# Output product and FFN of a streaming encoder layer as one unrolled sequence, with FFN weight scales taken per pair of column blocks

## The chip, the cores and the metric

The kernel runs on 1 core of a Trainium2 chip. The metric is the time of one execution on the device, in microseconds (us). TensorE (PE; its weight loads PEld) multiplies, VectorE (DVE), ScalarE (ACT) and GpSimd (POOL) do the rest, and SyncE (SP) issues all DMAs. TensorE's clock has two levels, 1.2 and 2.4 GHz; the profile calls the granted share 0.50 or 1.00.

## The reference

One layer of a hybrid encoder on 2048 prompt rows and 64 sample rows of width 1024 (and 16 meta rows that only give keys and values): projection, windowed and differential attention, and then

```python
h = x + concat(a, d) @ w_out                       # w_out 1024 x 1024
n = rms_norm(h, norm_ffn_g)
y = h + (silu(n @ w_gate) * (n @ w_up)) @ w_down   # w_gate, w_up 1024 x 2816, w_down 2816 x 1024
y = rms_norm(y, final_norm_g)
```

All data are float32. The kernel writes each factor as the sum of two float16 numbers, hi and lo, and forms three products for each (hi hi, hi lo, lo hi), so every matrix needs a scale, a power of two, that brings its largest element into range.

## The kernel before

The work goes in phases: `phase_weights_in` loads and splits `w_in`; `phase_project` projects 17 tiles of 128 rows (16 of the prompt, one of sample and meta rows); `phase_window` and `phase_differential` are the attention; `phase_scales` finds the scales of the remaining weights and splits `w_out`; `phase_output` and `phase_ffn` are the stages of the formula above. Each phase is a block in which every engine has its own program, synchronised by semaphores; blocks end with a barrier of all engines.

**The scan.** The scales of `w_gate`, `w_up` and `w_down` need their maxima. `phase_project` finds them beside its matmuls: SyncE loads each row tile's share of the three matrices (line 336, 704 KB each) into one of two buffers `w_scan`, and VectorE reduces it (line 418). `phase_scales` then takes the maximum over the partitions with one GpSimd all-reduce (line 1555) and VectorE works out all scales in a chain in which every instruction waits for the one before (lines 1558 to 1593, helpers on lines 106 to 121). ScalarE may write the high halves of `w_out` (line 1604) when the `w_out` part of the chain is done; VectorE writes the low halves (line 1596) when the whole chain is.

**The output product.** For a tile, ScalarE and VectorE split the attention's result (`mix_hi`, `mix_lo`, lines 1725 and 1671), TensorE transposes both halves (line 1775) into PSUM, ScalarE and VectorE copy them out, and TensorE forms two products of 24 matmuls each (lines 1794 to 1796). VectorE adds them to `x` (lines 1686 and 1688), ScalarE squares the row, GpSimd forms the reciprocal root (lines 1657 to 1662), ScalarE and VectorE write the normed row in two halves (lines 1743 and 1692), and TensorE transposes it (line 1784) for the FFN, one tile behind. TensorE's order in a tile i: first product, transposes of tile i+1, second product, transposes of the norm of tile i-1. Two buffers each hold the mix tile and the `x` tile.

**The FFN.** The 2816 columns are 11 pairs of blocks of 128. For each pair, TensorE multiplies six stretches t of 352 tokens by the gate and up columns of both blocks f (`gate_up`, 48 matmuls, lines 2022 to 2024); ScalarE applies silu (line 1984), VectorE multiplies (line 1915), and both split the result (lines 1988 and 1921). Then come 34 down products of six matmuls (17 row tiles, two halves; lines 2032 to 2034), which go to four PSUM banks in turn; VectorE adds each to the residual rows (line 1927). A product may start when the add that empties its bank is done:

```python
for j in range(2):
    for n in range(2):
        pe.wait_ge(h_ok, YS * i + 4 * k + (2 * j + n - 2))
        down(i, 2 * k + j, n, 2 * j + n, P)
```

Beside the down products ScalarE and VectorE split the next pair's gate and up weights (lines 1973 and 1903, eight chunks), and SyncE loads the pair after it. The first pair's weights are loaded and split ahead of the first matmul, after the barrier. The loops over row tiles, pairs and stretches are hardware loops (`Fori`). In the last pair VectorE also scales the finished rows and SyncE stores them.

## Time and profile before

| what | us |
|---|---|
| median of 3 runs | 3062.81 (3059.93 to 3063.81) |
| the profiled execution, its own time | 3064.61 |
| its span, first to last instruction | 3062.8 |
| TensorE busy in the span | 2747.4 (90%) |
| VectorE, ScalarE, GpSimd busy | 1555.3, 1156.2, 374.5 |
| mean granted TensorE clock | 0.942 |

A row of a timeline gives an instruction's start, its duration, engine, line, operation, what it writes and reads, and in brackets how long its engine was idle before it and whose work ended that. Matmuls are pipelined: their starts tell the pace, and their durations overlap.

### The profile page before, as it was taken

To read this page: it belongs to the slowest core of one execution; us is meant where nothing else is said; L and a number is where in the kernel's file an instruction comes from. 1 tells how busy PE (TensorE), PEld (TensorE's weight loads), DVE (VectorE), ACT (ScalarE), POOL (GpSimd) and SP (SyncE) were. 2 spreads that over 40 slices of the span, in tenths; PEclk is the share of its full clock that TensorE was granted. 3 is DMA by queue.
4 is the path that set the end of the run, shared out by engine and by line. 5 is a ranking of instruction groups with operands and counts; after the bars stand their busy time and mean duration, and the time that the engine had idled before them with its cause. 6 is when DMAs were issued, how large, how long until landed. Compare 5 with 4: busy or idle time off the path is not lost. (4 is left out here: it accounts for less than half of the span.)

```text
span 3062.8 us, 54590 instructions
## 1 busy us (share of the span) xinstructions
PE 2747.4 (90%) x20536; PEld 1698.7 (55%) x20536; DVE 1555.3 (51%) x2976; ACT 1156.2 (38%) x1995; POOL 374.5 (12%) x465
## 2 busy tenths in 40 slices
PE   0999998377689999958988999999999999999998
PEld 0666665244466677734545565555656556565564
DVE  6555554476679988744542414334142342424326
ACT  2344444466568888853432111211112111121113
POOL 0122221100014555530000000000000000000001
PEclk9999999576669999989998999999999999999999
DMA  4344443111141100122212011010100101011002
GB/s 176 113 164 161 160 164 124 51 47 44 45 81 36 33 9 22 36 76 95 91 49 74 0 41 34 7 41 0 41 12 29 41 0 41 0 41 41 0 14 113
DMA packets 137938, 179.91 MB, mean 59 GB/s; under 512 B 60658, under 2 KB 100562, under 8 KB 136818
## 3 DMA queue, kind: packets, MB, share of 16 engines
q1 hardware_dynamic: 137842, 178.61, 18.0%
q8 instruction: 62, 1.02, 0.1%
q14 instruction: 34, 0.28, 0.0%
HBM read 133.92 MB, written 42.17 MB: 57 GB/s over the span
## 5 line engine op out<-in xcount | busy, mean ns | idle before, releaser
L1984 ACT ACTIVATE silu<-gate_ps,scales 128x352 f32<-128x352 f32 x132 | 73.3, 556 | 1141.2 <-PE up_ps L2024 1141.2
L1915 DVE SCALAR_TENSOR_TENSOR act<-up_ps,scales,silu 128x352 f32<-128x352 f32 x132 | 77.1, 584 | 779.3 <-ACT silu L1984 779.3
L2022 PE MATMUL gate_ps<-ffn_inT_hi,gate_hi 128*128 x1056 | 331.3, 314 | 15.4 <-DVE up_lo L1903 15.4
L1927 DVE SCALAR_TENSOR_TENSOR residual_rows<-down_ps,scales,residual_rows 128x512 f32<-128x512 f32 (+1 forms) x374 | 278.8, 748 | 118.4 <-PE down_ps L2034 117.4
L2024 PE MATMUL gate_ps<-ffn_inT_hi,gate_lo 128*128 x1056 | 331.1, 314 | 0.0
L2023 PE MATMUL gate_ps<-ffn_inT_lo,gate_hi 128*128 x1056 | 331.1, 314 | 0.0
L2024 PE MATMUL up_ps<-ffn_inT_hi,up_lo 128*128 x1056 | 330.0, 313 | 0.0
L2023 PE MATMUL up_ps<-ffn_inT_lo,up_hi 128*128 x1056 | 330.0, 313 | 0.0
L2022 PE MATMUL up_ps<-ffn_inT_hi,up_hi 128*128 x1056 | 330.0, 313 | 0.0
L2032 PE MATMUL down_ps<-down_hi,act_hi 128*128 128x512 f16 (+1 forms) x748 | 283.8, 379 | 0.0
L2033 PE MATMUL down_ps<-down_lo,act_hi 128*128 128x512 f16 (+1 forms) x748 | 283.5, 379 | 0.0
L2034 PE MATMUL down_ps<-down_hi,act_lo 128*128 128x512 f16 (+1 forms) x748 | 283.5, 379 | 0.0
L604 PE MATMUL z_ps<-w_in_hi,normT_hi 128*128 128x384 f16 x816 | 267.0, 327 | 2.1 <-ACT normT_hi L488 1.1
L605 PE MATMUL z_ps<-w_in_lo,normT_hi 128*128 128x384 f16 x816 | 266.8, 327 | 0.0
L606 PE MATMUL z_ps<-w_in_hi,normT_lo 128*128 128x384 f16 x816 | 266.7, 327 | 0.0
L1328 DVE TENSOR_REDUCE drow_max_parts<-dmax_ps 128x1 f32<-128x512 f32 (+3 forms) x328 | 182.4, 577 | 49.6 <-PE dmax_ps L1453 46.9
L1430 ACT ACTIVATE dp_hi_full<-ds_ps,scales 128x512 f16<-128x512 f32 (+2 forms) x272 | 175.1, 644 | 44.6 <-PE do_ps L1501 26.3
L1287 POOL TENSOR_TENSOR dp_lo_full<-dp_full,dp_hi_full 128x512 f16<-128x512 f32 x144 | 169.9, 1190 | 147.0 <-ACT dp_full L1430 146.4
L1501 PE MATMUL do_ps<-keys_values,dp_lo_full 128*128 128x129 f16 x976 | 182.1, 222 | 0.0
L1500 PE MATMUL do_ps<-keys_values,dp_hi_full 128*128 128x129 f16 x976 | 181.9, 222 | 0.0
L1499 PE MATMUL do_ps<-keys_values,dp_hi_full 128*128 128x129 f16 x976 | 181.8, 222 | 0.0
L1894 POOL TENSOR_TENSOR final_stats<-final_stats 128x1 f32<-128x1 f32 x17 | 4.2, 249 | 1437.5 <-ACT gate_hi L2007 1437.5
(271 smaller groups left out, 5651.1 us busy)
## 6 DMA issues: line engine op xcount, KB each, us to landing
w_scan<-in_w_gate SPq DMA_DIRECT2D x16, 704.0 KB, 6.8
w_scan<-in_w_up SPq DMA_DIRECT2D x16, 704.0 KB, 8.1
w_scan<-in_w_down SPq DMA_DIRECT2D x16, 704.0 KB, 4.0
gate<-in_w_gate SPq DMA_DIRECT2D x22, 512.0 KB, 6.0
up<-in_w_up SPq DMA_DIRECT2D x22, 512.0 KB, 7.3
down<-in_w_down SPq DMA_DIRECT2D x22, 512.0 KB, 3.3
keys_values<-in_w_in SPq DMA_DIRECT2D x8, 1152.0 KB, 15.2
x_tile<-in_x SPq DMA_DIRECT2D x17, 512.0 KB, 3.4
```

Of the source, the lines that this page charges most:

```text
L604: nc.tensor.matmul(out, xh, WH[:, kc, c], start=kc == 0, stop=False)
L605: nc.tensor.matmul(out, xh, WL[:, kc, c], start=False, stop=False)
L606: last = nc.tensor.matmul(out, xl, WH[:, kc, c], start=False, stop=kc == KC - 1)
L1328: last = nc.vector.tensor_reduce(out[:, 0, :], MB[p.bank][rows, a:b], AX.X, ALU.max)
L1501: last = nc.tensor.matmul(out, pl, vt(VH, t, gr.h, r), start=False, stop=u.k == plan.last[gr.index, u.c], skip_group_check=True)
L1927: nc.vector.scalar_tensor_tensor(H[0:rows, at:at + 512], YP[(2 * t + n) % 4][0:rows, :], SC[0:rows, S_YI:S_YI + 1], H[0:rows, at:at + 512] ...
L2022: nc.tensor.matmul(out, FH[w][:, k, c], nh, start=k == 0, stop=False)
L2023: nc.tensor.matmul(out, FH[w][:, k, c], nl, start=False, stop=False)
L2024: last = nc.tensor.matmul(out, FL[w][:, k, c], nh, start=False, stop=k == KC - 1)
L2032: nc.tensor.matmul(out, ah, DH[:, f, c], start=f == 0, stop=False)
L2033: nc.tensor.matmul(out, ah, DL[:, f, c], start=False, stop=False)
L2034: last = nc.tensor.matmul(out, al, DH[:, f, c], start=False, stop=f == 1)
```

## The change

The scan and its buffers leave the projection; a cleared tile `CT` takes the place of one of them for the cached rows. `phase_scales` keeps the scales of `w_out` alone. `phase_output` and `phase_ffn` become `phase_output_ffn`, one block without a loop instruction: every tile and every pair is written out. The FFN's buffers lie over those of the output product (`F`, `FH`, `FL` over the mix tiles, `AH` to `AF` over `w_out`), and its gate and up PSUM banks are those of the transposes. The mix tile has one buffer, and `x` is loaded straight into the residual rows.

The scales of a pair's gate and up weights come from two VectorE reductions over the loaded weights (`max_gate_up`, 2048 columns each), a GpSimd all-reduce and a chain of 17 small VectorE instructions (`gate_up_scales`); those of the down weights from two reductions of 1024 columns (`max_down`), an all-reduce and a chain of 11 (`down_scales`). For the first pair they stand after output tiles 8, 9 and 12 and in the first stretches; for the next pair i+1 in the program of pair i: gate and up maxima after stretches 3 and 4, down maxima after stretch 5, the gate and up scales before the first add of the down stage, the down scales after row tile 5. The first pair's weights are loaded behind tile 4 and split in the last tile's step. In the first pair the last tile's norm is transposed between the two blocks f of the first stretch.

```diff
-        WS = [g.sb(f"w_scan{n}", [P, WCH], f32, ctx) for n in range(2)]
+        CT = g.sb("cached_tile", [P, D], f32, ctx)
...
-                    for w in range(3):
-                        n = (b + w) % 2
-                        at, used = reg(i * WCH), reg(3 * i + w - 1)
-                        if not (first and w == 0):
-                            sp.wait_ge(scanned, used)
-                        sp.dma_start(WS[n][:, :], scan[w][:, bass.ds(at, WCH)]).then_inc(ws_in[n], 16)
...
+                nc.gpsimd.memset(CT[:, :], 0.0).then_inc(ones_ok, 1)
+                pool.wait_ge(ones_ok, 6)
...
-                def scan_max(i, b, w):
-                    n = (b + w) % 2
-
-                    dve.wait_ge(ws_in[n], scan_count(i, b, w) * 16)
-                    nc.vector.tensor_reduce(MW[:, bass.ds(i * 3 + w, 1)], WS[n][:, :], AX.X, ALU.max,
-                                            apply_absolute_value=True).then_inc(scanned, 1)
...
-                        if k < 3 and not last:
-                            scan_max(i, b, k)
...
-                link(nc.vector.tensor_reduce(MA[:, 1:2], mw[:, :, 0:2], AX.XY, ALU.max))
-                link(nc.vector.tensor_reduce(MA[:, 2:3], mw[:, :, 2:3], AX.XY, ALU.max))
-                nc.vector.tensor_reduce(MA[:, 3:4], GF[:, :], AX.X, ALU.max, apply_absolute_value=True).then_inc(local, 1)
+                nc.vector.tensor_reduce(MA[:, 1:2], GF[:, :], AX.X, ALU.max, apply_absolute_value=True).then_inc(local, 1)
...
+                link(nc.vector.tensor_copy(col(S_EG), EX[:, 1:2]))
...
-                link(nc.vector.tensor_tensor(col(S_F3), E_g, E_gu, ALU.add))
-                pow2(nc, link, col(S_G), col(S_F4), col(S_T), TI[:, 0:1], col(S_F3), -1.0, 393.0)
...
-                link(nc.vector.tensor_scalar(GF[:, :], GF[:, :], col(S_G), None, ALU.mult))
...
+def phase_output_ffn(g, WOR, U, H, N2, GF):
...
+        M = view(U, b1, 2048, f32)
+        SH, SL = U[:, b1 + 2048:b1 + 3072], U[:, b1 + 3072:b1 + 4096]
...
+        YP = [YO[0][0], YO[0][1], YO[1][0], YO[1][1]]
+        GP = [[T[:, :].bitcast(f32) for T in TT] for TT in (TM, TN)]
...
+                def load_tile(i):
+                    if i:
+                        sp.wait_ge(ml_ok, i)
+                    sp.dma_start(M, g.mix[i * P:(i + 1) * P, :]).then_inc(m_in, 16)
+                    sp.dma_start(hrow(i), dram["x"][i * P:(i + 1) * P, :]).then_inc(x_in, 16)
...
+                for i in range(NTT):
+                    load_tile(i)
+                    if i == 4:
+                        load_gate_up(0)
...
+                def max_gate_up(i):
+                    pool.wait_ge(gu_max, i + 1)
+                    nc.gpsimd.partition_all_reduce(ME[:, 0:2], ML[:, 0:2], P, RMAX).then_inc(gu_all, 1)
...
+                for i in range(NTT):
+                    rstd(i)
+                    if i == 10:
+                        max_gate_up(0)
+                max_down(0)
+                for i in range(1, PAIRS):
+                    max_gate_up(i)
+                    max_down(i)
...
+                def max_gate_up(i, w):
+                    dve.wait_ge(gu_in[w], 16 * (i + 1))
+                    if w == 0 and i:
+                        dve.wait_ge(gu_sc, i)
+                    last = nc.vector.tensor_reduce(ML[:, w:w + 1], F[w].rearrange("p k n -> p (k n)"), AX.X, ALU.max,
+                                                   apply_absolute_value=True)
+                    if w == 1:
+                        last.then_inc(gu_max, 1)
+
+                def max_down(i):
+                    if i:
+                        dve.wait_ge(d_sc, i)
+                    for f in range(2):
+                        dve.wait_ge(d_in[f], 16 * (i + 1))
+                        last = nc.vector.tensor_reduce(ML[:, 2 + f:3 + f], DW[f], AX.X, ALU.max, apply_absolute_value=True)
+                    last.then_inc(d_max, 1)
...
+                def clamped(out, src_f, mult, add):
+                    link(nc.vector.tensor_scalar(out, src_f, float(mult), float(add), ALU.mult, ALU.add))
+                    link(nc.vector.tensor_scalar(out, out, 1.0, 254.0, ALU.max, ALU.min))
+
+                def top_exponent(out, a):
+                    link(nc.vector.tensor_tensor(out, ME[:, a:a + 1], ME[:, a + 1:a + 2], ALU.max))
+                    exponent(nc, link, out, FI[:, 0:1], out)
+                    link(nc.vector.tensor_scalar(out, out, 30.0, 220.0, ALU.max, ALU.min))
...
+                def gate_up_scales(i):
+                    dve.wait_ge(gu_all, i + 1)
+                    top_exponent(fe(6), 0)
+                    link(nc.vector.tensor_tensor(fe(6), fe(6), col(S_EG), ALU.add))
+                    clamped(fe(F_G), fe(6), -1.0, 393.0)
+                    clamped(fe(F_GI), fe(F_G), -1.0, 246.0)
+                    clamped(fe(F_ACT), fe(6), -2.0, 626.0)
+                    link(nc.vector.tensor_tensor(fe(7), fe(F_GI), fe(F_ACT), ALU.add))
+                    clamped(fe(F_CU), fe(7), 1.0, -127.0)
+                    link(nc.vector.tensor_copy(FI[:, 0:4], FE[:, 0:4]))
+                    link(nc.vector.tensor_scalar(PS[:, i, 0:4].bitcast(i32), FI[:, 0:4], 23, None, ALU.arith_shift_left))
+                    nc.vector.tensor_scalar(GS[i % 2][:, :], GF[:, :], ps(i, F_G), None, ALU.mult).then_inc(gu_sc, 1)
...
+                def down_scales(i):
+                    dve.wait_ge(d_all, i + 1)
+                    top_exponent(fe(8), 2)
+                    clamped(fe(F_D), fe(8), -1.0, 266.0)
+                    link(nc.vector.tensor_tensor(fe(9), fe(F_D), fe(F_ACT), ALU.add))
+                    clamped(fe(F_YI), fe(9), -1.0, 381.0)
+                    link(nc.vector.tensor_copy(FI[:, 4:6], FE[:, 4:6]))
+                    nc.vector.tensor_scalar(PS[:, i, 4:6].bitcast(i32), FI[:, 4:6], 23, None, ALU.arith_shift_left).then_inc(d_sc, 1)
...
+                mix_lo(0)
+                mixT_lo_out(0)
+                for i in range(NTT):
+                    if i < NT:
+                        mix_lo(i + 1)
+                    if i:
+                        norm_lo(i - 1)
+                    if i == NT:
+                        for k in range(5):
+                            split_lo(0, k)
+                    residual(i, 0)
+                    if i < NT:
+                        mixT_lo_out(i + 1)
+                    if i == NT:
+                        for k in range(5, KC):
+                            split_lo(0, k)
+                        n2_lo_out(i - 1)
+                    residual(i, 1)
+                    if 0 < i < NT:
+                        n2_lo_out(i - 1)
+                    if i in (8, 9):
+                        max_gate_up(0, i - 8)
+                    if i == 12:
+                        gate_up_scales(0)
+                norm_lo(NT)
+                n2_lo_out(NT)
+                for i in range(PAIRS):
+                    last = i == PAIRS - 1
                     for t in range(TB):
...
+                        for f in range(2):
+                            act_mul(i, t, f)
+                        for f in range(2):
+                            act_lo(i, t, f)
+                        if i == 0 and t == 0:
+                            max_down(0)
+                        if i == 0 and t == 1:
+                            down_scales(0)
+                        if t in ((2, 3) if i == 0 else (0, 1)):
+                            down_lo(i, t % 2)
+                        if not last and t in (3, 4):
+                            max_gate_up(i + 1, t - 3)
+                        if not last and t == 5:
+                            max_down(i + 1)
+                    if not last:
+                        gate_up_scales(i + 1)
                     for t in range(NTT):
...
+                        for n in range(2):
+                            add(i, t, n)
                         if t % 2 == 0 and t // 2 < KC and not last:
                             split_lo(i + 1, t // 2)
+                        if not last and t == 5:
+                            down_scales(i + 1)
...
+                for i in range(NTT):
+                    if i < NT:
+                        mix_hi(i + 1)
+                    if i:
+                        norm_hi(i - 1)
+                    if i < NT:
+                        mixT_hi_out(i + 1)
+                    if i:
+                        n2_hi_out(i - 1)
+                    if i == NT:
+                        for k in range(KC):
+                            split_hi(0, k)
+                    squares_out(i)
...
+                            if t == 0 and f == 0 and w == 0:
+                                pe.wait_ge(gu_lo, KC * i + k + 1)
...
+                def down(i, t, n):
+                    rows = P if t < NT else DEC
+                    y = YS * i + 2 * t + n
+                    if y >= 4:
+                        pe.wait_ge(h_ok, y - 3)
+                    out = YP[(2 * t + n) % 4][0:rows, :]
...
+                mixT(0)
+                for i in range(NTT):
+                    product(i, 0)
+                    if i < NT:
+                        mixT(i + 1)
+                    product(i, 1)
+                    if i:
+                        normT(i - 1)
+                for i in range(PAIRS):
+                    for t in range(TB):
                         for f in range(2):
+                            if i == 0 and t == 0 and f == 1:
+                                normT(NT)
+                                pe.wait_ge(n2_hi, NTT)
+                                pe.wait_ge(n2_lo, NTT)
...
+                    pe.wait_ge(d_lo, 2 * i + 2)
+                    if i == 0:
+                        pe.wait_ge(ho_ok, OUT_Y)
+                    for t in range(NTT):
+                        if t in (0, NT - 3):
+                            pe.wait_ge(al_ok, 2 * TB * i + 2 * TB - (2 if t == 0 else 0))
                         for n in range(2):
+                            down(i, t, n)
```

## Rows read from the trace of the kernel before

**Rows 1.** Busy time by stretch: length, then PE, PEld, DVE, ACT, POOL, clock, DMA share, GB/s.
```profile
82.00:520.00 438.00, 436.75 (x3088) 275.82 (x3088) 240.62 (x399) 173.69 (x230) 90.07 (x133) 1.00 0.44 151
1390.00:1596.00 206.00, 205.67 (x1322) 108.23 (x1321) 108.86 (x146) 84.06 (x110) 14.96 (x48) 0.99 0.22 74
...
1620.00:3055.00 1435.00, 1434.28 (x8580) 840.11 (x8578) 518.29 (x835) 248.14 (x487) 11.87 (x32) 1.00 0.08 28
...
1619.60:1625.10 5.50, 5.47 (x19) 2.92 (x20) 0.00 (x0) 0.00 (x0) 0.00 (x0) 0.50 0.00 0
```

**Rows 2.** Timeline of PE from the last output product to the first FFN matmul.
```profile
1595.42 0.61 PE L1784 MATMUL hnT_ps<-identity,hnorm_hi 128*128 128x128 f16 x8
...
1602.39 1.03 PE L1784 MATMUL hnT_ps<-identity,hnorm_hi 128*128 128x128 f16 x8 [5.91 <-DVE hnorm_lo L1692]
...
1619.63 0.47 PE L2022 MATMUL gate_ps<-ffn_inT_hi,gate_hi 128*128 x1 [15.35 <-DVE up_lo L1903]
```

**Rows 3.** Timeline of ACT and DVE in the scales phase.
```profile
1363.18 4.26 ACT L1604 ACTIVATE w_out_hi<-wout,scales 128x1024 f16<-128x1024 f32 x4 [21.54 <-DVEq L1580]
...
1363.23 0.16 DVE L1582 TENSOR_TENSOR scales<-exponents 128x1 f32<-128x1 f32 x1
...
1368.60 5.25 DVE L1596 SCALAR_TENSOR_TENSOR w_out_lo<-wout,scales,w_out_hi 128x1024 f16<-128x1024 f32 x4
```

**Rows 4.** Groups of instructions: busy us, mean ns of one, idle time before.
```profile
L758 POOL MEMSET wp<- 128x512 f32 x6 | 3.2, 526 | 0.3
...
L1391 DVE TENSOR_REDUCE w_out_max<-w_out_scan 128x4 f32<-128x1024 f32 x8 | 9.7, 1217 | 0.2
```

**Rows 5.** Timeline of POOL, at the first norm and in the scales phase.
```profile
76.12 0.18 POOL L366 TENSOR_TENSOR row_stats<-row_stats 128x1 f32<-128x1 f32 x1 [10.30 <-issue]
...
1359.45 0.39 POOL L1555 PARTITION_ALL_REDUCE max_everywhere<-max_parts  x1 [9.49 <-issue]
```

**Rows 6.** DMA issues by line: count, KB each, median us to landing.
```profile
mix_tile<-mix_scratch SPq DMA_DIRECT2D x17, 512.0 KB, 4.4
```

**Rows 7.** Timeline of DVE and PE in an output tile.
```profile
1576.43 0.75 DVE L1671 SCALAR_TENSOR_TENSOR mix_lo<-mix_tile,scales,mix_hi 128x512 f16<-128x512 f32 x1 [1.96 <-ACT mix_hi L1726]
...
1577.10 0.69 DVE L1672 SCALAR_TENSOR_TENSOR mix_lo<-mix_tile,mix_hi 128x512 f16<-128x512 f32 x1
...
1578.10 0.61 PE L1775 MATMUL mixT_ps<-identity,mix_hi 128*128 128x128 f16 x8
```

**Rows 8.** Timeline of ACT and DVE between output product and FFN.
```profile
1596.52 1.02 ACT L1747 ACTIVATE ffn_inT_hi<-hnT_ps 128x1024 f16<-128x1024 f16 x1 [6.76 <-PE hnT_ps L1784]
1597.44 1.05 ACT L1737 ACTIVATE hnorm_hi<-residual_rows 128x1024 bf16<-128x1024 f32 x1
...
1611.66 0.51 ACT L1973 ACTIVATE gate_hi<-gate,gain_ffn 128x256 f16<-128x256 f32 x1 [6.32 <-DMA up<-in_w_up]
...
1612.60 0.48 DVE L1903 SCALAR_TENSOR_TENSOR gate_lo<-gate,gain_ffn,gate_hi 128x256 f16<-128x256 f32 x1 [7.59 <-ACT up_hi L1973]
...
1618.58 0.48 DVE L1903 SCALAR_TENSOR_TENSOR up_lo<-up,gain_ffn,up_hi 128x256 f16<-128x256 f32 x1
```

**Rows 9.** Timeline of PE and DVE at the start of a down stage.
```profile
1838.41 0.38 PE L2032 MATMUL down_ps<-down_hi,act_hi 128*128 128x512 f16 x1
...
1840.86 1.40 DVE L1927 SCALAR_TENSOR_TENSOR residual_rows<-down_ps,scales,residual_rows 128x512 f32<-128x512 f32 x2
...
1843.59 0.38 PE L2032 MATMUL down_ps<-down_hi,act_hi 128*128 128x512 f16 x1
```

**Rows 10.** Timeline of PE in the differential stage, the instructions after an idle time.
```profile
902.50 0.61 PE L1464 MATMUL dmax_ps<-identity,dq_lo_max 128*66 128x128 f16 x8 [1.36 <-DVE drow_max_parts L1328]
...
905.49 0.58 PE L1453 MATMUL dmax_ps<-keys_values,dqT_hi_hi 128*128 128x512 f16 x1 [1.48 <-DVE drow_max_parts L1331]
```

**Rows 11.** Busy time by stretch behind these idle times; columns as in the first group.
```profile
904.90:908.30 3.40, 2.81 (x16) 1.88 (x17) 3.24 (x6) 1.17 (x4) 1.14 (x2) 0.50 0.02 5
908.30:912.00 3.70, 3.70 (x49) 2.96 (x48) 3.31 (x7) 3.67 (x8) 2.14 (x2) 1.00 0.12 40
```

More of the change, by code:

```diff
@@ L439, in _ @@
                 dve.wait_ge(x_in[0], 32)
[L440 removed]
+                dve.wait_ge(ones_ok, 6)
                 norm_lo(0, 0)
@@ new lines, in _ @@
+                norm_hi(NT)
+                n2_hi_out(NT)
+                for i in range(PAIRS):
+                    last = i == PAIRS - 1
+                    for t in range(TB):
+                        for f in range(2):
+                            silu(i, t, f)
+                        for f in range(2):
+                            act_hi(i, t, f)
+                        if t in ((2, 3) if i == 0 else (0, 1)):
+                            down_hi(i, t % 2)
+                    for k in range(KC) if not last else ():
+                        split_hi(i + 1, k)
@@ new lines, in normT, with product @@
+                def normT(i):
+                    pe.wait_ge(nl_ok, i + 1)
+                    if i:
+                        pe.wait_ge(n2_hi, i)
+                        pe.wait_ge(n2_lo, i)
+                    for src_, dst in ((NH, TN[0]), (NL, TN[1])):
+                        for k in range(KC):
+                            last = nc.tensor.transpose(dst[:, k * P:(k + 1) * P], src_[:, k * P:(k + 1) * P], g.ident[:, :])
+                    last.then_inc(tn_ok, 1)
+                def product(i, n):
+                    if n == 0:
+                        pe.wait_ge(mt_hi, i + 1)
+                        pe.wait_ge(mt_lo, i + 1)
+                    if i:
+                        pe.wait_ge(ho_ok, 2 * i + n - 1)
+                    for m in range(2):
+                        for k in range(4 * m, 4 * m + 4):
+                            hi, lo = MT[i % 2][0][:, k, :], MT[i % 2][1][:, k, :]
+                            out = YO[n][m][:, :]
+                            nc.tensor.matmul(out, hi, WO[:, k, half[n]], start=k % 4 == 0, stop=False)
+                            nc.tensor.matmul(out, hi, WOL[:, k, half[n]], start=False, stop=False)
+                            last = nc.tensor.matmul(out, lo, WO[:, k, half[n]], start=False, stop=k % 4 == 3)
+                    last.then_inc(yo_ok, 1)
```

575 lines of the change are left out of this document (222 added, 353 removed).

## Prediction, made before the changed kernel was run

> **What bounds the kernel now.** I read the busy time by stage first. [Rows 1] show three stages in which TensorE works practically without a break at full clock: the projection (436.75 of 438.00 us busy), the output product (205.67 of 206.00) and the FFN (1434.28 of 1435.00). In these a part that is removed from VectorE, from a DMA queue or from loop control buys nothing unless TensorE waited for it, and a part that is added costs nothing until TensorE has to wait. So the question is only where TensorE stands still today and where it will stand still afterwards.
>
> It stands still in two places that the change touches. Between the last output product and the FFN [rows 2] it finishes the transposes of tile 15 at 1595.42 to about 1596.3, waits 5.91 us for the last tile's norm, and then 15.35 us more until 1619.63; after that it runs 5.5 us at granted clock 0.50 [rows 1], so that 19 matmuls take as long as 38 would. And at the scales of the output weights VectorE works through a chain of tiny instructions before it may write the low halves [rows 3].
>
> **The change part by part.** All times are against the profiled execution, 3064.6 us, which is 1.8 above the median of the runs.
>
> *The scan leaves the projection: 0.* 48 reductions of 1.61 us and 48 loads go, but they lie beside a TensorE that is 99.7% busy; at most the 1.25 us that it was idle [rows 1] can come back. In exchange GpSimd clears a tile of 1024 columns before it can serve the first norm. A clear of 512 columns took 0.526 us [rows 4] and GpSimd was late there already (10.30 us of idle time with no releaser in the trace, [rows 5]), so I put the whole of an estimated 1.0 us on the path; bounds -1.3 to +1.1.
>
> *Shorter scale chain: -4.3.* From 1363.23 to 1368.60 VectorE did 28 tiny instructions, 0.192 us each, that belong to the FFN; they go. Its first low half could then start once ScalarE's first high half is there, 1363.18 + 4.26/4 and about 0.1, that is at 1364.3 and not at 1368.60 [rows 3]. The eight low halves, then a barrier, then the tile loads follow in series, so all of it counts. Bounds -3.5 to -5.
>
> *One buffer in place of two for the mix tile: 0.* The next load is now issued when the low half of the tile before is written. A load lands in 4.4 us [rows 6], ScalarE's and VectorE's split of the tile takes 1.3 + 1.4, and a tile lasts 206/17 = 12.1 us [rows 1], so about 5 us are left over. The Trainium skill (Trainium Kernel Development and Optimization, Best Practices) asks for double buffers so that DMA overlaps compute. By that rule, if each of 16 loads showed in full, it would be +70; by the rows it is 0, and I take the rows.
>
> *Maxima and scales inside the output tiles: +1.0.* VectorE idles 1.96 us before it writes a mix tile's low half [rows 7], which ends about 0.3 us before TensorE's transposes need it (1577.10 + 0.69 against 1578.10). The two reductions of 2048 columns (one of 1024 took 1.217, [rows 4]; estimated 2.3 each) fit into that; the 17 instructions of the scales after tile 12 (17 x 0.192 = 3.3) are 1.3 too long, of which 1.0 reaches TensorE. GpSimd's all-reduce comes between two norms there: it started 9.49 us after GpSimd's last work [rows 5], and its return to ordinary work could be as slow. A tile lasts 12.1, so 0 to +6 once.
>
> *No barrier before the FFN: -12.* Count from the end of the last product, T = 1595.42. Today the second half of the first FFN block (column half f = 1) starts when 48 matmuls are done: 19 by 1625.1 at 0.29 us, the other 29 at half of that, so at 1629.3 or T+33.9. With the change ScalarE first copies tile 15 out (done at T+2.0, [rows 8]) and then splits the already loaded weights: 16 copies at 0.40 us, with VectorE's 16 low halves at the same pace 0.94 us behind [rows 8]. VectorE's program puts the residual of the last tile (two steps like the adds of [rows 9], 1.4) after the fifth of eight chunks: the low halves end at T+2.0+0.94+6.0+0.48+1.4 = T+10.8. Then come the copy of tile 15 (1.0 at ScalarE's price) and the second residual (1.4): T+13.2. From there squares, rstd and norm to the transposes of tile 16 take as long as today, 1597.44 to 1602.39 or 4.95 us [rows 2, 8]: T+18.2. Two sets of transposes (1.03 each at half clock, a little overlapped: 1.9) and the copies (1.0) put the second half at T+21. TensorE does the first half meanwhile, in pieces, waiting for weights and for the norm. 34 - 21 = 13, less 1 for a clock that may still be low. Bounds -10 to -14.
>
> *Straight code in place of loops: -0.5.* The FFN idled 0.72 us in all [rows 1]; no more can be won.
>
> *The scales of the next pair, ten times: +38.* This is the large term. Each pair's down stage is 34 products of six matmuls that go to four PSUM banks in turn. The fifth may start only when VectorE has added the first into the residual. In the pair shown [rows 9] the first down matmul is at 1838.41 (call it U) and the fifth product begins at 1843.59, U+5.18, without a wait. VectorE ends the last low half of the activations at 1840.86, U+2.45, and adds at once; with 0.7 for the add there are 2.0 us to spare. The change puts at exactly this point of VectorE's program the two reductions of 1024 columns over the next down weights (1.217 each, [rows 4]: 2.4) and the 17 instructions of the next gate and up scales (3.3). 5.7 in a slack of 2.0 leaves +3.8 for each of the ten pairs that have a successor. Queued behind them on VectorE are the adds, and for the scales ScalarE's next weight split, which TensorE needs only after the whole down stage, 34 products of 1.295 or 44 us. Bounds +3.0 (an instruction 10% shorter) to +4.8 (the all-reduce of the gate and up maxima adds 1 us; I expect none, since it is asked for some 14 us earlier and its delay was at most 9.49, [rows 5]). The other new pieces on VectorE (reductions of 2.3 at t = 3 and 4, the down scales of 11 x 0.192 = 2.1 after tile 5) meet 7.0 us (48 matmuls) between gate blocks and four free banks, and cost 0.
>
> *The clock after each such stop: +20.* In the differential stage, two idles of 1.36 and 1.48 us close together [rows 10] were followed by 3.40 us at clock 0.50 before it came back [rows 11]. A stop of 3.8 us in an FFN at full clock is longer than either. If the clock falls for 3.4 us each time, 1.7 us are lost; twice that if a second such stretch follows. I take 2.0 a pair; bounds 0 and 3.4.
>
> Sum: +1.0 - 4.3 + 0 + 1.0 - 12 - 0.5 + 38 + 20 = +43.2, so 3107.8 in a profile and **3106** as a median.
>
> **Rivals.** *The clock stays up* in the FFN's stops: they stand between dense stretches, unlike those of the differential stage. Then 20 us fall away: 3086. Against it stand [rows 10, 11]. The Trainium skill (TensorE: Matmul & The Clock Gate, on cycling through PSUM banks) tells of matmul groups that wait for their banks and lose throughput to a clock that falls and recovers between them; by it the sum is 3106, without it 3086, and [rows 10, 11] side with it. Chance 0.20.
>
> *The clock falls for two stretches* at each stop: 3.4 a pair, 3120. Chance 0.15.
>
> *Faster: the scales hide.* If VectorE reached the first add by U+4.4, the four banks would carry TensorE through and only the gains would stay: 1.0 - 4.3 + 1.0 - 12 - 0.5 = -14.8, 3048. The place is the gap between the last activation low half and the first add. It decides at 2.0 us of added work, against 5.7 by the rows; were reductions or chain three times as fast there, or the down maxima already taken by then, it would happen. The program order of VectorE speaks against it. Chance 0.07.
>
> *The single mix buffer shows*, by the skill's rule above: 16 x 4.4 on top, 3176. Chance 0.03.
>
> *The change doesn't do what it says* at the boundary: the weights' maxima arrive late, because the load behind tile 4 and two all-reduces share their queues with the tiles, and half of the 12 is lost: 3112, inside the range. A mix of half stops and no clock loss would land near no change; chance 0.04.
>
> **How the numbers follow.** The forecast itself has 0.51, the rivals 0.20, 0.15, 0.07, 0.03 and 0.04. The range 3074 to 3124 takes in the first rival with stops of 3.0 instead of 3.8 (3086 - 8, and 4 for the boundary) and the second with 4 more; it leaves out the faster case, no change and the single buffer. 0.2% is 6 us, about what a measurement of this kernel can tell from no change: faster 0.07, same 0.04, slower 0.89.
>
> **What would show it.** In the profile afterwards the waits of TensorE must have a line of ten entries of about 3.8 us, down product for VectorE's add, always at the fifth product of a pair; the granted clock must drop to 0.50 behind each; pairs must last about 136 us where they lasted 130 (1434.28/11, [rows 1]). The idle time before the FFN must shrink from 21.3 us [rows 2] to under 10, in pieces. Wrong would be: no wait at the fifth product (then the time is below 3060), a full clock through the FFN (3086), or a new wait in the output tiles for the mix tile's DMA.

## The result, and the profile after

The changed kernel takes 3107.01 us (median of six executions), the kernel before 3063.94 us in the same comparison: 1.0118 times, 95% interval 1.008 to 1.0156. The six are not of one kind: four took 3106.8 to 3109.8 and two 3083.1 and 3083.6. The profiled execution is one of the four (3109.84, span 3108.1 against 3062.8: 45.3 longer).

The change reuses buffers, so names differ: in the FFN `mixT_ps` and `hnT_ps` hold gate and up products, `y_ps` the down products, `w_out_halves` the activations, `tail_buffers` the weights. The waits of TensorE from 1600 us to the end (waited for; us in total, times, longest):

```profile
PE y_ps L2073 <- DVE residual_rows L1842: 33.5, 10, 3.4
PE hnT_ps L2032 <- DVE tail_buffers L1752: 1.7, 1, 1.7
PE mixT_ps L2060 <- DVE tail_buffers L1817: 1.1, 1, 1.1
PE hnT_ps L2060 <- ACT ffn_inT_hi L1940: 0.7, 1, 0.7
```

The first line is the forecast one: ten waits, equally long, of a down product for VectorE's add. One of them, on VectorE's timeline and then on TensorE's:

```profile
1693.97 1.17 DVE L1836 TENSOR_TENSOR w_out_halves<-w_out_halves 128x352 f16<-128x352 f32 x2
1695.05 2.34 DVE L1774 TENSOR_REDUCE pair_max<-tail_buffers 128x1 f32<-128x1024 f32 x2
1697.31 0.15 DVE L1784 TENSOR_TENSOR pair_fields<-pair_max_all 128x1 f32<-128x1 f32 x1
...
1700.36 0.23 DVE L1799 TENSOR_SCALAR gain_scaled<-gain_ffn,pair_scales 128x8 f32<-128x8 f32 x1
1700.50 1.40 DVE L1842 SCALAR_TENSOR_TENSOR residual_rows<-y_ps,pair_scales,residual_rows 128x512 f32<-128x512 f32 x2
```

```profile
1692.61 0.38 PE L2073 MATMUL y_ps<-w_out_halves 128*128 128x512 f16 x1
...
1697.57 0.38 PE L2075 MATMUL y_ps<-w_out_halves 128*128 128x512 f16 x1
1701.31 0.61 PE L2073 MATMUL y_ps<-w_out_halves 128*128 128x512 f16 x1 [3.35 <-DVE residual_rows L1842]
1701.71 0.63 PE L2074 MATMUL y_ps<-w_out_halves 128*128 128x512 f16 x1
```

The down stage begins at 1692.61. VectorE has written the last low half of the activations at 1695.05, then reduces the next down weights (2.26) and runs the chain (3.19), and adds only at 1700.50. The fifth product starts at 1701.31, 8.70 behind the first, where it was 5.18 [rows 9]: 3.52 lost by the starts. The chain follows the reductions without a gap, so the all-reduce of the gate and up maxima held nobody up.

Behind the stop the matmuls come 0.40 to 0.43 apart instead of 0.216. Busy time by stretch (columns as in [rows 1]): the projection, the output product, the stretch between, the rest of the FFN, and the clock behind the first, the third and the fourth stop:

```profile
80.80:518.80 438.00, 436.86 (x3088) 276.14 (x3088) 171.05 (x351) 173.68 (x229) 89.70 (x133) 1.00 0.21 75
1386.00:1592.60 206.60, 205.83 (x1311) 107.73 (x1310) 113.02 (x162) 84.52 (x111) 15.32 (x49) 0.99 0.26 88
1592.60:1612.20 19.60, 12.83 (x82) 6.68 (x81) 11.57 (x23) 10.34 (x22) 0.93 (x3) 0.83 0.08 28
1612.20:3099.00 1486.80, 1453.27 (x8531) 840.84 (x8532) 627.17 (x1166) 238.67 (x479) 18.73 (x52) 0.98 0.08 27
...
1701.30:1704.30 3.00, 3.00 (x8) 1.08 (x9) 2.93 (x6) 3.00 (x9) 0.00 (x0) 0.50 0.01 3
1971.80:1977.40 5.60, 5.53 (x14) 1.96 (x15) 3.72 (x8) 5.60 (x15) 0.00 (x0) 0.50 0.00 0
1977.40:1990.00 12.60, 12.60 (x60) 5.75 (x59) 10.23 (x27) 0.29 (x1) 0.00 (x0) 1.00 0.01 2
2107.10:2113.90 6.80, 5.62 (x14) 2.05 (x15) 4.85 (x11) 6.29 (x16) 0.00 (x0) 0.50 0.00 0
```

By the spacing of the matmuls, the stretches at half clock behind the ten stops (the low stretches) last 2.96, 3.31, 5.52, 5.53, 5.52, 5.85 and four times 5.86 us: 52.1 in all. At half clock half of that is lost, 26.1. By the granted clock the first two stretches are 3.4 us long and the other eight 6.8, of which the first 1.1 to 1.3 lie in the stop itself: at the fourth stop the clock falls at 2107.10, and the fifth product starts at 2108.28.

The other place is the one between output product and FFN, on TensorE's timeline:

```profile
1592.65 1.06 PE L2032 MATMUL hnT_ps<-identity,tail_buffers 128*128 128x128 f16 x16
1596.53 0.32 PE L2060 MATMUL mixT_ps<-ffn_inT_hi,tail_buffers 128*128 128x352 f16 x1 [2.83 <-DVE tail_buffers L1817]
...
1601.96 0.47 PE L2060 MATMUL mixT_ps<-ffn_inT_hi,tail_buffers 128*128 128x352 f16 x1 [1.09 <-DVE tail_buffers L1817]
...
1610.43 1.07 PE L2032 MATMUL hnT_ps<-identity,tail_buffers 128*128 128x128 f16 x16 [1.73 <-DVE tail_buffers L1752]
1612.19 0.48 PE L2060 MATMUL hnT_ps<-ffn_inT_hi,tail_buffers 128*128 128x352 f16 x1 [0.69 <-ACT ffn_inT_hi L1940]
```

The two idles of 5.91 and 15.35 [rows 2] have become pieces of 2.83, 1.09, 1.73 and 0.69 and some of 0.2. From the end of the last output product to the first down product it was 112.8 (1595.42 to 1708.2) and is 99.96 (1592.65 to 1692.61).

The 45.3 by stage, from the starts of TensorE's work in the two profiles: projection done 0.9 earlier; the unchanged attention another 0.2; the scales phase 3.0 shorter; output product 1.3 longer (210.44 against 209.17); between 12.8 shorter; from the first down product on 60.9 longer, which is 35.2 for ten stops and 26.1 for the clock, less 0.4.

### The profile page after: what moved, and what is told of

Same layout as the page of the kernel before. It is cut to its first block, busy times and chain, and to the rows that moved or that the text cites. A ratio compares the mean times of both kernels' runs of the same rounds, so it can differ in the third digit from the quotient of the medians.

```text
span 3108.1 us, 51273 instructions
## 1 busy us (share of the span) xinstructions
PE 2782.1 (90%) x20536; PEld 1706.0 (55%) x20536; DVE 1597.9 (51%) x3251; ACT 1144.4 (37%) x1986; POOL 381.7 (12%) x486
## 4 chain that ended last, share of the span: by engine, by line
PE 52%; DVE 3%; ACT 1%; issue 0%; DMA 0%; POOL 0%; POOLq 0%; DVEq 0%; ACTq 0%
PE hnT_ps L2060 5%; PE hnT_ps L2062 5%; PE hnT_ps L2061 5%; PE y_ps L2073 5%; PE mixT_ps L2060 5%; PE mixT_ps L2062 5%; PE mixT_ps L2061 5%; PE y_ps L2074 5%; PE y_ps L2075 5%; PE y_ps L2045 2%; PE y_ps L2046 2%; PE y_ps L2047 2%; DVE pair_max L1774 1%; PE mixT_ps L2022 1%; PE hnT_ps L2032 0%
## 5 line engine op out<-in xcount | busy, mean ns | idle before, releaser
L2060 PE MATMUL mixT_ps<-ffn_inT_hi,tail_buffers 128*128 128x352 f16 x1056 | 331.2, 314 | 4.4 <-DVE tail_buffers L1817 4.3
L1842 DVE SCALAR_TENSOR_TENSOR residual_rows<-y_ps,pair_scales,residual_rows 128x512 f32<-128x512 f32 (+1 forms) x374 | 276.0, 748 | 108.1 <-PE y_ps L2075 107.0
L2060 PE MATMUL hnT_ps<-ffn_inT_hi,tail_buffers 128*128 128x352 f16 x1056 | 330.7, 313 | 0.7 <-ACT ffn_inT_hi L1940 0.7
L2062 PE MATMUL mixT_ps<-ffn_inT_hi,tail_buffers 128*128 128x352 f16 x1056 | 331.2, 314 | 0.0
L2061 PE MATMUL mixT_ps<-ffn_inT_lo,tail_buffers 128*128 128x352 f16 x1056 | 331.1, 314 | 0.0
L2061 PE MATMUL hnT_ps<-ffn_inT_lo,tail_buffers 128*128 128x352 f16 x1056 | 330.8, 313 | 0.0
L2062 PE MATMUL hnT_ps<-ffn_inT_hi,tail_buffers 128*128 128x352 f16 x1056 | 330.7, 313 | 0.0
L2073 PE MATMUL y_ps<-w_out_halves 128*128 128x512 f16 (+1 forms) x748 | 295.1, 394 | 33.5 <-DVE residual_rows L1842 33.5
L1969 ACT ACTIVATE w_out_halves<-mixT_ps,pair_scales 128x352 f32<-128x352 f32 x66 | 36.5, 553 | 705.5 <-PE mixT_ps L2062 705.5
L2074 PE MATMUL y_ps<-w_out_halves 128*128 128x512 f16 (+1 forms) x748 | 293.6, 393 | 0.0
L2075 PE MATMUL y_ps<-w_out_halves 128*128 128x512 f16 (+1 forms) x748 | 292.9, 392 | 0.0
L1830 DVE SCALAR_TENSOR_TENSOR w_out_halves<-hnT_ps,pair_scales,w_out_halves 128x352 f32<-128x352 f32 x66 | 38.5, 584 | 434.6 <-ACT w_out_halves L1969 434.6
L1830 DVE SCALAR_TENSOR_TENSOR w_out_halves<-mixT_ps,pair_scales,w_out_halves 128x352 f32<-128x352 f32 x66 | 38.5, 584 | 288.0 <-ACT w_out_halves L1969 288.0
L1478 PE MATMUL do_ps<-keys_values,dp_hi_full 128*128 128x129 f16 x976 | 183.3, 223 | 0.0
```

Of the source, the lines that this page charges most:

```text
L1478: nc.tensor.matmul(out, ph, vt(VL, t, gr.h, r), start=False, stop=False, skip_group_check=True)
L1842: nc.vector.scalar_tensor_tensor(out, YP[(2 * t + n) % 4][0:rows, :], PS[0:rows, i, F_YI:F_YI + 1], out, ALU.mult, ALU.add).then_inc(h_ok, 1)
L2060: nc.tensor.matmul(out, FH[w][:, k, c], nh, start=k == 0, stop=False)
L2061: nc.tensor.matmul(out, FH[w][:, k, c], nl, start=False, stop=False)
L2062: last = nc.tensor.matmul(out, FL[w][:, k, c], nh, start=False, stop=k == KC - 1)
L2073: nc.tensor.matmul(out, ah, DH[:, f, half[n]], start=f == 0, stop=False)
```

## The experiments

Where profiles are compared, I count from a matmul on, because the unchanged differential stage alone took between 497.7 and 505.3 us in these profiles.

**e1: the ten pieces of work moved away from the adds.**

```diff
-                        if not last and t in (3, 4):
-                            max_gate_up(i + 1, t - 3)
-                        if not last and t == 5:
+                        if not last and t in (2, 3):
+                            max_gate_up(i + 1, t - 2)
+                        if not last and t == 4:
                             max_down(i + 1)
-                    if not last:
-                        gate_up_scales(i + 1)
+                        if not last and t == 4:
+                            gate_up_scales(i + 1)
```

> Change: the next pair's down maxima and its gate and up scales go from the start of the down stage to the stretch t = 4 (gate and up maxima to t = 2 and 3). Theory A, VectorE's 5.45 us of work ahead of the first add make the ten stops, and the clock falls because of the stops: no stop is left, the granted clock stays at 1.00 through the FFN, and the time falls from 3109.8 in the profile by 35.2 (ten times 3.52, by the starts of the fifth products) and 26.1 (half of 52.1 us of low stretches) to about 3048. Rival B, the stop hangs on the maxima themselves (the all-reduce or the load of the down weights) and not on their place: the stops stay or turn up at another place, above 3090. Rival C, the low clock in the FFN has another cause than the stops (the program without loops): stops gone, low stretches still there, about 3074.

Measured: 3040.89, 0.9918 of the kernel before (0.9904 to 0.9931). Busy time of the FFN behind the last norm:

```profile
1604.20:3030.00 1425.80, 1425.78 (x8531) 835.12 (x8532) 627.68 (x1166) 237.58 (x479) 18.70 (x52) 1.00 0.09 28
```

TensorE idles 0.02 us in 1425.8, at full clock, with the same instructions on VectorE. From the first output product to the end the profile has 1661.55 us against 1722.9: 61.3 less, which is 35.2 + 26.1. The time is lower than the 3048 expected because the stages ahead, which the edit does not touch, were 7.7 shorter in this profile. B and C fall: place alone made the stops, and the clock was low because of them.

**e2 to e4 and e9: other amounts of the same work.** In this order, e2 moves only the down maxima, e3 only the chain (with the gate and up maxima at t = 2 and 3, as in e1), e9 one of the two down reductions (`max_down` there takes the blocks f that it is given):

```diff
-                        if not last and t == 5:
+                        if not last and t == 4:
                             max_down(i + 1)
```

```diff
+                        if not last and t == 4:
+                            gate_up_scales(i + 1)
...
-                    if not last:
-                        gate_up_scales(i + 1)
```

```diff
-                        if not last and t == 5:
-                            max_down(i + 1)
+                        if not last and t in (4, 5):
+                            max_down(i + 1, (t - 4,))
```

and e4 runs the chain twice:

```diff
                     dve.wait_ge(gu_all, i + 1)
-                    top_exponent(fe(6), 0)
...
+                    for n in range(2 if i else 1):
+                        top_exponent(fe(6), 0)
...
```

> Change: only the down maxima go to the stretch t = 4; the chain of 17 instructions stays ahead of the first add. Theory A: 3.19 us of work less the slack of 1.93 (5.45 less 3.52) leaves a stop of 1.26 in each of ten pairs, 12.6 over e1, that is 3061 if the clock stays up; if it falls for 3.4 us behind each such short stop, another 17, 3078. By A in its strict form (the clock falls only behind long stops) 3061. Rival B: stops of about 3.5 as in the changed kernel, if the maxima are not what delays. Rival C: low stretches as in the changed kernel, 3087.

> Change: only the chain of gate and up scales goes to t = 4 (gate and up maxima to t = 2 and 3); the down maxima of 2.26 us stay ahead of the first add. Theory A: 2.26 less 1.93 leaves 0.33 in each pair, 3.3 in all, clock up: 3052. Rival B: stops of 3.5 stay if the down maxima are held up by their load: above 3090. Rival C: 3078.

> Change: the chain of gate and up scales is worked out twice at its place (16 instructions more, 3.1 us). Theory A: the stops grow by 3.1 to 6.6 each, 31 more in all; the clock falls behind each at least as long as in the changed kernel, so 3141 with the same low stretches, up to 3150 with longer ones. A theory in which the low clock is a fixed share of the stop would give 3109.8 + 31 + 23 = 3164. Rival B: a second chain in the shadow of another wait costs less than 31: below 3130.

> Change: of the two reductions over the next down weights the first goes to the stretch t = 4, the second and the chain stay ahead of the first add. 1.13 + 3.19 = 4.32 us less the slack of 1.93 gives ten stops of 2.39, between those of e2 (1.28, no low clock behind them) and those of the changed kernel (3.52, 26 us lost to the clock); 24 over e1 without the clock. Theory A, what the clock costs grows with the stop: 5 to 20 us on top, 3070 to 3085. Rival, it is all or nothing: 3065 with the clock up, or 3091 with the whole 26.

| | VectorE's work ahead of the first add | stop in the profile, each of ten | low stretches behind the ten | median, ratio and interval |
|---|---|---|---|---|
| e1 | 0 | none | none | 3040.89, 0.9918 (0.9904 to 0.9931) |
| e3 | 2.26 | 0.16 | none | 3048.26, 0.994 (0.9926 to 0.9954) |
| e2 | 3.19 | 1.10 | none | 3055.89, 0.9965 (0.9952 to 0.9977) |
| e9 | 4.32 | 2.23 | four, 3.34 to 3.40 | 3072.29, 1.003 (1.002 to 1.004) |
| changed | 5.45 | 3.35 | ten, 2.96 to 5.86 | 3107.01, 1.0118 (1.008 to 1.0156) |
| e4 | 8.5 | 6.42 | ten, 2.54 to 5.95 | 3133.25, 1.0216 (1.0202 to 1.023) |

The waits of TensorE that the table rests on, of e2, e3, e4 and e9:

```profile
PE y_ps L2073 <- DVE residual_rows L1842: 11.0, 10, 1.1
```

```profile
PE y_ps L2073 <- DVE residual_rows L1842: 1.6, 10, 0.2
```

```profile
PE y_ps L2074 <- DVE residual_rows L1843: 64.1, 10, 6.4
```

```profile
PE y_ps L2074 <- DVE residual_rows L1843: 22.3, 10, 2.2
```

Each further microsecond of work is a further microsecond of stop, from 1.9 on: the slack. (By the starts of the products a stop is 0.17 longer than its wait.) The medians of e2, e3 and e4 lie 4 to 8 us below the times worked out, as that of e1 does (3041 for 3048); from the first output product on, e3 is 3.4 longer than e1 and e2 13.4, where 3.3 and 12.6 were expected. For e4 the profile from the first output product on is 88.8 longer than e1's: ten stops of 6.6, and 22.8 for 45.6 us of low clock. The clock does not follow the stop in proportion: behind twice the stop it was low a little less than in the changed kernel. At 1.10 it never fell in ten stops, at 2.23 in four of ten; e9 is 31 slower than e1, 24 for the stops and 7 for the clock, inside what theory A allowed. At a single stop of e9, though, it was all (3.3 to 3.4 us low) or nothing; what grows from e2 to e9 is how many stops the clock falls at. The busy time of e9 behind its first and its second stop shows both:

```profile
1697.50:1700.90 3.40, 3.40 (x9) 1.21 (x8) 2.52 (x5) 3.40 (x10) 0.00 (x0) 0.50 0.01 2
1830.90:1840.00 9.10, 9.09 (x43) 4.13 (x44) 8.01 (x15) 5.82 (x15) 0.00 (x0) 1.00 0.00 1
```

**e5: the changed kernel again, and e10, e11: when does the clock fall?** e10 is the changed kernel with the order of e7 (below) between output product and FFN; e11 puts the work back ahead of the add in pairs 0, 2, 4, 6 and 8 of e1:

```diff
-                        if not last and t == 4:
+                        if not last and t == (4 if i % 2 else 5):
                             max_down(i + 1)
-                        if not last and t == 4:
+                        if not last and t == 4 and i % 2:
                             gate_up_scales(i + 1)
...
+                    if not last and i % 2 == 0:
+                        gate_up_scales(i + 1)
```

> The changed kernel once more, unaltered: its six executions gave four times near 3107 and two near 3083, and only one of the slower ones has a profile. Theory A, the ten stops are the same in both and the 24 us are low stretches of TensorE's clock behind them: times fall again into two groups near 3107 and 3083, a profile of a faster one has ten stops of 3.35 and at most 5 us of low stretches in the down stages (against 52), one of a slower one 45 to 55. Rival: the two groups differ in another stage or in the length of the stops.

> Change: the changed kernel with the order of e7 between output product and FFN, and the ten stops kept as they are; the stops come 9.5 us earlier and are the same otherwise. Theory A, what the clock costs belongs to the stop itself: 3106 less 9.5 is 3097 in nearly all executions. Rival, it depends on the moment at which the stops fall, as the two groups of the changed kernel's executions let one think: 3035 of e7 plus 35.2, that is 3070 to 3075, in some or all executions.

> Change, on top of e1: in every second pair (0, 2, 4, 6, 8) the down maxima and the chain are put back ahead of the first add. Five stops of 3.52, 17.6 over e1. Theory A, each stop has a clock cost of its own, 1.5 to 2.9 (half of the low stretches of 2.96 to 5.86 seen): 3041 + 17.6 + 7 to 15 = 3066 to 3073, low stretches behind all five. Rival, the clock falls only where a stop follows the one before at the spacing of the changed kernel: 3059, clock up.

Measured: e5 3106.16 (3105.62 to 3107.94, four executions, 1.0136, 1.012 to 1.0151), with the ten waits and low stretches of 3.39, 3.32 and eight times 5.85 to 5.87. The faster group did not come back. In e10 it did: four executions took 3097.0 to 3099.4, the other two 3080.4 and 3072.2, at mean granted clocks of 0.934 to 0.936 and 0.943 and 0.945; ratio 1.0082 (1.0054 to 1.0111). The profiled one, of 3097, has the ten waits

```profile
PE y_ps L2072 <- DVE residual_rows L1842: 33.5, 10, 3.4
```

and low stretches of 5.52 to 5.87 behind all. Theory A holds in four of six executions; one of the other two is the rival's (3070 to 3075), and one, 3080, lies between. So the same stops cost 26 to 29 us of clock in most executions and by their times far less in some; that the stops themselves are alike in those is inferred, since none of the faster executions has a profile; in the thirteen profiles of this study the differential stage, the part that varies most where nothing was edited, varies by 7.5, not by 24. e11 took 3066.98 (1.0009, 1.0 to 1.0018): five stops of 3.35, and low stretches of 2.92, 3.40, 3.39, none, and 3.33, so the rival with the clock up (3059) falls, and theory A misses one of five. Its five waits:

```profile
PE y_ps L2075 <- DVE residual_rows L1842: 16.8, 5, 3.4
```

A stop 265 us from the next thus costs about 1.3 for the clock on average, one 136 us from the next up to 2.9. What decides about a single stop, I did not find out.

**e6 and e7: what the missing barrier is worth, and what it leaves.** Both start from e1. e6 loads early but splits behind the last norm, as the kernel before did:

```diff
                     squares_out(i)
                 norm_hi(NT)
                 n2_hi_out(NT)
+                for k in range(KC):
+                    split_hi(0, k)
```

(the same on VectorE, and the last `normT` ahead of the first gate block). e7 splits sooner:

```diff
+                    if i == NT:
+                        for k in range(KC):
+                            split_hi(0, k)
                     if i:
                         n2_hi_out(i - 1)
-                    if i == NT:
-                        for k in range(KC):
-                            split_hi(0, k)
                     squares_out(i)
```

and VectorE does `residual(NT, 1)` ahead of `n2_lo_out(NT - 1)`.

> Change, on top of e1: the first pair's weights are loaded early as in e1, but split only behind the last tile's norm, and the last norm is transposed ahead of the FFN, as in the kernel before; no barrier. Measured from the end of the last output product to the first down product (112.8 in the kernel before, 99.96 in the changed one, 99.8 in e1). Theory A, the gain comes mostly from splitting while the last norm is made: most of it goes, 107 to 112, that is 7 to 12 slower than e1. Rival, it comes from the barrier and the load that no longer stand there: about 103, 3 slower than e1.

> Change, on top of e1: in the last tile's step ScalarE splits the first pair's weights ahead of its copy of tile 15's transposed norm, and VectorE adds the second half of the last tile's residual ahead of its copy of the same. Theory A, TensorE's stops at this place are the queue order of ScalarE (split behind a copy that waits for the transposes behind the last product): the first gate block follows the transposes at once, the second starts about 12 us behind the last product and not 19.5, first down product at about 91 us, 9 faster than e1 (3032 if e1 is 3041). Rival, the split itself is too slow or disturbs the last tiles on ScalarE and VectorE: less than 4 faster, with stops of TensorE inside the last output tile.

Measured: e6 3042.13 (0.9927, 0.9914 to 0.9941), 101.3 from the last product to the first down product, 1.5 more than e1. My theory falls, the rival holds: of the 13 that the change gained here, some 11 go to the barrier, the load behind it, and to matmuls that start with the first split chunk and not behind the last, which e6 does not tell apart; splitting beside the norm gave 1.5. The two long waits of e6 show why:

```profile
PE hnT_ps L2028 <- DVE tail_buffers L1752: 7.1, 1, 7.1
PE mixT_ps L2056 <- DVE tail_buffers L1817: 2.5, 1, 2.5
```

Behind the norm's wait, which was there before [rows 2], only 2.5 are left of the 15.35.

e7: 3035.15 (0.9906, 0.989 to 0.9921), 90.2 from the last product to the first down product, as expected, with the second half of the first block 11.4 behind the last product. On ScalarE's timeline the split of 6.47 now ends 0.6 behind the last product, where in the changed kernel it began 2.0 behind it:

```profile
1578.31 6.47 ACT L1954 ACTIVATE tail_buffers<-tail_buffers,gain_scaled 128x256 f16<-128x256 f32 x16
1585.25 1.02 ACT L1939 ACTIVATE ffn_inT_hi<-hnT_ps 128x1024 f16<-128x1024 f16 x1 [0.47 <-PE hnT_ps L2031]
```

From the first output product on its profile is 8.9 shorter than e1's; by the medians it is 5.7 faster, where 9 was expected. It has the lowest time of this study, though its interval overlaps that of e1; by the two ratios it is some 65 us faster than the changed kernel.

**e8: the head of the projection.** In the kernel before, the first two loads of the scan wait for the first norm:

```diff
-                        if not (first and w == 0):
+                        if first and w == 0:
+                            sp.wait_ge(hi_ok, 1)
+                        else:
                             sp.wait_ge(scanned, used)
```

> Change, on the kernel before: the first two loads of the scan wait until the first row tile's norm is written; nothing else. Theory A, these two loads of 704 KB took bandwidth from the first row tile's own, so that ScalarE's squares began 1 us later: first transposes at 77.2 us and not 78.5, as in the changed kernel, the rest unchanged (within 2 of the kernel before). Rival, the changed kernel's earlier start has another cause (its shorter program, or GpSimd): still 78.5.

Measured in one execution: 3068.1, inside the 3062.5 to 3068.6 of the kernel before in the same comparison, so the time as a whole shows no gain. The first transposes come at 76.67 and not at 78.48, but not by the way that I expected: ScalarE's squares began only 0.14 earlier (69.01, 69.15), and its norm, which waits for GpSimd, 5.31 behind them instead of 6.98.

```profile
69.97 0.19 ACT L481 ACTIVATION_READ_ACCUMULATOR norm_hi<-x_tile 128x1 f32 x1
75.47 1.15 ACT L484 ACTIVATE norm_hi<-x_tile,row_stats 128x1024 f16<-128x1024 f32 x1 [5.31 <-POOL row_stats L373]
```

In the changed kernel the squares began 1.05 earlier and the gap was 6.78. GpSimd's idle time ahead of its first norm work was 10.30 [rows 5], is 8.47 in e8, and is 8.0 to 8.7 in the eleven profiles without the scan. That the scan's first loads cost the head 1 to 2 us fits all of these; how they delay GpSimd, with one profile of the kernel before, stays open.

## Why the prediction was right

Predicted 3106 (3107.8 in a profile), measured 3107.01 (3109.84). The sum of +43.2 came out at +45.3. The two large terms are right in mechanism. That the median lies within 1 us of the forecast is luck: the clock cost 6 more than forecast, the stops 3 less and the scan 2 less, and two of the six executions took 24 us less.

*The ten stops, +38: 35.2.* Place, count and mechanism are as forecast: always the fifth product, ten entries, VectorE's queue; a pair lasts 135.2 to 136.5, where about 136 was forecast. The slack was put at 2.0 and is 1.93; the work at 5.7 and is 5.45, as the reductions and the chain each came a little shorter. e1, e3, e2, e9 and e4 show the slack directly.

*The clock, +20: 26.1 in the profile.* The step from [rows 10, 11] was right in kind and too small: I took 2.0 a pair, it was 1.5, 1.7 and then 2.8 to 2.9. At those eight stops the second rival's two stretches of 3.4 came true; they cost less than its 3.4 us a pair because the clock fell before TensorE resumed. In two of six executions it was close to the first rival, "the clock stays up": 3083 measured, 3086 worked out. As far as the times and mean clocks tell, that rival and the forecast are thus not two answers of which one is true, but two ways in which the same program runs. The Trainium skill (TensorE: Matmul & The Clock Gate, section "A second HAM failure mode: psum-queue depth-cycling") speaks of short idle times between groups of matmuls that cycle through PSUM banks, and of a clock that falls and recovers between them; the stretches at 0.50 agree, and e2 shows ten such waits of 1.10 behind which it did not fall.

*No barrier, -12: -12.8.* The size was right, the second half of the first block starts at T+19.5 (T+21 forecast), and the idle time there is 6.8 (under 10 forecast). The reason given was half wrong: I counted the overlap of split and norm, and e6 shows that without it 11 of the 13 remain.

*Shorter scale chain, -4.3: -3.0.* The chain itself gave 4.0: from the end of the all-reduce to the first low half it was 8.8 and is 4.7. But the all-reduce, whose input was ready 1.5 us sooner, began later:

```profile
1354.60 0.16 DVE L1542 TENSOR_REDUCE max_parts<-gain_ffn 128x1 f32<-128x8 f32 x1
1360.03 0.17 DVE L120 TENSOR_SCALAR tmp_int<-max_everywhere 128x2 int32<-128x2 int32 x1 [5.26 <-POOL max_everywhere L1532]
...
1364.71 5.25 DVE L1557 SCALAR_TENSOR_TENSOR w_out_halves<-tail_buffers,scales,w_out_halves 128x1024 f16<-128x1024 f32 x4 [1.27 <-ACT w_out_halves L1565]
```

*Scan out of the projection, +1.0: -0.9.* As said, TensorE's stage stayed as long (436.86 busy of 438.00). The failed step is "I put the whole of an estimated 1.0 us on the path": the clear took 1.27 on GpSimd from 65.15 to 66.42 and was done 2.8 ahead of ScalarE's squares (69.25), which GpSimd's first norm work needs. That work began at 74.87, 5.6 behind the squares; in the kernel before it was 5.8 (70.30 to 76.12). Of the 10.30 in [rows 5] GpSimd thus spent 4.5 waiting for the squares, and the clear went into such time. The rest is GpSimd's own delay, as I had read it, and the clear did not lengthen it; e8 shows it shorter without the scan's first loads.

*Output tiles, +1.0: +1.3.* 0.61 is the wait behind the 17 instructions of tile 12, where 1.0 was forecast; the rest is a longer low clock at the first product (5.10, 3.79 before). GpSimd was idle for 6.95 us behind the all-reduce. The squares that its next work needs were there at 1535.18, so 2.4 of that is a delay (0.08 in the tile behind it), and it cost TensorE nothing:

```profile
1530.22 0.37 POOL L1703 PARTITION_ALL_REDUCE pair_max_all<-pair_max  x1 [6.03 <-issue]
1537.54 0.20 POOL L1694 TENSOR_TENSOR h_stats<-h_stats 128x1 f32<-128x1 f32 x1 [6.95 <-issue]
```

*One mix buffer, 0: 0.* In the output tiles TensorE waits for no DMA; its only waits are two for VectorE:

```profile
PE mixT_ps L2022 <- DVE tail_buffers L1732: 0.8, 2, 0.6
```

The Trainium skill (Trainium Kernel Development and Optimization, Best Practices) advises double buffers so that DMA overlaps compute. Here the load overlaps with one buffer too, and the +70 that I had worked out for that rule did not come.

*Loops, -0.5: 0.* The term was misread. From the first down product to the end the kernel before took 1354.57 us and e1, which has no loop, 1354.58; a pair lasts 130.17 in both. The 0.72 of idle time in [rows 1] is the end of that stretch, behind the last matmul of the FFN; up to there TensorE never idles:

```profile
1708.30:3054.20 1345.90, 1345.90 (x8005) 782.94 (x8003) 503.82 (x810) 235.54 (x464) 11.63 (x32) 1.00 0.08 27
```

The 0.4 left over in the last stage lies in the 26.1, read from the spacing of the matmuls: the ten pairs lengthened by 60.9, which leaves 25.7 for the clock.

## What to carry to other kernels

Work for the next round belongs where its engine has slack, and that is read at the instruction behind it in the same queue: here 5.45 us of tiny work cost ten times 3.5 to 6.4, and nothing when it stood a stretch earlier, on an engine busy only 51% of the time. Count a short stop of TensorE with the clock behind it, but as a range and not a number. When a barrier goes, look which of the waits behind it was the long one; here the same order of work without the barrier was already 11 of the 13 us gained, and moving a split ahead of a copy that waits brought some 9 more in the profile.

## What was not expected of the hardware

The same program runs in two groups of times, 24 us apart, with the clock behind equal stops low in one and, by the mean granted clock (0.946 against 0.933), less often in the other; no execution of the faster group has a profile. Behind equal stops of 2.23 us the clock fell four times in ten. GpSimd was idle for 6.03 us ahead of its first all-reduce between two norms, whose input was long there (1512.26), and for 6.95 behind it, 2.4 of them with the next input there; where an all-reduce followed another in the FFN it began 0.1 behind its input (1683.11 after 1683.01).
